# First two memory units side by side by quarters, the next two units' weights in another buffer

### What does this kernel compute?

```python
h = rmsnorm(x, ln_g[l])
proj = h @ w_in[l]                      # a, b, g_v, c_q, c_z, d_*, g_z, g_u by segments
...
m = rmsnorm(mem, mem_norm_g[l])         # mem: 256 x 2048
mk, mv = jnp.split(m @ w_mem_kv[l], 2, axis=-1)   # 4 heads each
scores = jnp.einsum('bshd,bmhd->bhsm', cq, mk) * XA_HEAD_DIM ** -0.5
```

### What was edited?

Memory and weight quarters of units 0 and 1 arrive and are multiplied in turn. The weights of units 2 and 3 are loaded into `ahead`, which lies where the first 8 tiles of `act_hi` are. The upper half of the memory's operand lies in buffers that are idle then (`parts`, `w_lo_t`, `vtok_t`), so that the upper half of `act_lo` takes low parts of x from unit 2 on; x is taken upper half first. The x rows are squared ahead of the memory's, whose scales are applied behind the units on g_v. There are 10 warm-up matmuls where there were 6.

```diff
+X_ORDER = [*range(KT // 2, KT), *range(KT // 2)]
+X_HI = {1: range(0, 3), 2: range(3, 6), 3: range(6, 9), 4: range(9, 12), 5: range(12, 14), 6: range(14, 16)}
+X_LO = {2: range(0, 2), 3: range(2, 4), 4: range(4, 6), 5: range(6, 8)}
+ROW_ORDER = [2, 3, 4, 5, 0, 1]
+ROW_AT = {4: 0, 5: 1, 6: 2}
...
+        with ExitStack() as shared:
+            ahead = shared.enter_context(nc.sbuf_tensor("ahead", [P, 8 * S], F32))
         act_hi = sb("act_hi", [P, KT * S], F32R)
...
+        def memory(k):
+            if k < KT // 2:
+                return act_lo[:, k * S:(k + 1) * S]
+            j = k - KT // 2
+            if j < 4:
+                return parts[:, j * S:(j + 1) * S]
+            t, j = (w_lo_t, j - 4) if j < 6 else (vtok_t, j - 6)
+            return t[:, j * S:(j + 1) * S]
+        def weights(u):
+            if isinstance(u, int) and u in (2, 3):
+                return ahead[:, (u - 2) * 4 * S:(u - 1) * 4 * S]
+            return raw[u % 2][:, :]
...
@@ sync
                 sp.dma_start(raw[0][:, c], w[0][:, c]).then_inc(sem[f"early_in{q}"], 16)
-                sp.dma_start(MEMRAW[:, m], memT[:, m]).then_inc(sem[f"early_in{q}" if q else "par_in"], 16)
-            load(1, 1)
-            with sp.Fori(0, (U_END - 3) // 2) as i:
+                sp.dma_start(MEMRAW[:, m], memT[:, m]).then_inc(sem[f"mem_in{q}" if q else "par_in"], 16)
+                sp.dma_start(raw[1][:, c], w[1][:, c]).then_inc(sem[f"early_in{q}" if q else "next_in"], 16)
+            for u in (2, 3):
+                sp.wait_ge(sem["hi"], 2 * u - 2)
+                sp.dma_start(weights(u), w[u]).then_inc(sem["early_in1" if u % 2 else "next_in"], 16)
+            sp.wait_ge(sem["hi"], 8)
+            sp.wait_ge(sem["lo"], 8)
+            load(4, 0)
+            load(5, 1)
+            with sp.Fori(2, (U_END - 3) // 2) as i:
@@ gpsimd
             pool.wait_ge(sem["early_in3"], 32)
-            for q in range(4):
+            for q in (2, 3, 0, 1):
...
-            for t in range(MT):
-                pool.dma_start(ROWS[t], rows_in[t]).then_inc(sem[f"slot_in{t}"], 16)
-            for t in range(MT, MT + XT):
-                pool.wait_ge(sem["row_sq"], t - 1)
-                pool.dma_start(ROWS[t % 2], rows_in[t]).then_inc(sem[f"slot_in{t % 2}"], 16)
+            for i in range(MT + XT):
+                if i >= 2:
+                    pool.wait_ge(sem["row_sq"], i - 1)
+                pool.dma_start(ROWS[i % 2], rows_in[ROW_ORDER[i]]).then_inc(sem[f"slot_in{i % 2}"], 16)
@@ scalar
                 A(w_hi[0][:, c], raw[0][:, c], ACT.Copy).then_inc(sem["hi"], 1)
+                act.wait_ge(*((sem[f"mem_in{q}"], 16) if q else (sem["par_in"], 32)))
+                for k in range(4 * q, 4 * q + 4):
+                    A(memory(k)[:, 0:MEM], MEMRAW[:, k * MEM:(k + 1) * MEM], ACT.Copy,
+                      scale=par[:, C_MEM + k:C_MEM + k + 1]).then_inc(sem["act_hi"], 1)
                 if q == 0:
-                    act.wait_ge(sem["par_in"], 32)
...
-            hi(1, 1)
+                    act.wait_ge(sem["next_in"], 16)
+                A(w_hi[1][:, c], raw[1][:, c], ACT.Copy).then_inc(sem["hi"], 1)
...
+            row_squares(XT - 1)
             act.wait_ge(sem["cst_in"], 16)
+            row_scales(MT, MT + XT, XT)
...
+            for i in range(XT, MT + XT):
+                row_squares(i)
+            row_scales(0, MT, MT + XT)
@@ vector
+                dve.wait_ge(sem["hi"], 2 * q + 2)
+                V.tensor_tensor(w_lo[1][:, c], raw[1][:, c], w_hi[1][:, c].bitcast(F32), ALU.subtract).then_inc(sem["lo"], 1)
-            lo(1, 1)
...
                 if u == 7:
-                    dve.wait_ge(sem["mem_free"], 1)
-                    for k in range(KT // 2):
-                        x_low(k)
+                    for i in range(KT // 2, KT):
+                        if i % 4 == 0:
+                            dve.wait_ge(sem["tiles"], i // 4 - 1)
+                        x_low(i)
...
                 if u < 6:
                     lo(u + 2, u % 2)
+                    for i in X_LO.get(u, ()):
+                        x_low(i)
...
-            for k in range(KT // 2, KT):
-                x_low(k)
@@ tensor
-            for _ in range(6):
+            for _ in range(10):
                 mm(pb[0][:, 0:MEM], WARM[:, 0:P], WARM[:, 0:MEM])
-            for u in range(8):
+            for q in range(4):
+                mem_gemm(0, [q])
+                mem_gemm(1, [q])
+            for u in range(2, 8):
                 mem_gemm(u)
...
-            mm(pb[5][:, 0:MEM], C["ones"], DIAG[:, 0:MT * P]).then_inc(sem["mr_ps"], 1)
...
+            pe.wait_ge(sem["diag"], 2)
+            mm(pb[5][:, 0:MEM], C["ones"], DIAG[:, 0:MT * P]).then_inc(sem["x_ps"], 1)
```

More of the change, by code:

```diff
@@ L36 @@
 U_END = U_O2 + KT
-X_HI = {1: range(0, 3), 2: range(3, 6), 3: range(6, 8), 4: range(8, 11), 5: range(11, 13), 6: range(13, 16)}
+X_ORDER = [*range(KT // 2, KT), *range(KT // 2)]
+X_HI = {1: range(0, 3), 2: range(3, 6), 3: range(6, 9), 4: range(9, 12), 5: range(12, 14), 6: range(14, 16)}
+X_LO = {2: range(0, 2), 3: range(2, 4), 4: range(4, 6), 5: range(6, 8)}
 MT, XT = 2, 4
-ROW_AT = {3: 0, 4: 1, 5: 2, 6: 3}
+ROW_ORDER = [2, 3, 4, 5, 0, 1]
+ROW_AT = {4: 0, 5: 1, 6: 2}
 M1 = XA + DN
@@ L211, in build @@
         names = """consts_in cst_in par_in tile_in0 tile_in1 tile_in2 tile_in3 early_in0 early_in1 early_in2 early_in3 w_in0 w_in1 hi lo unit evac act_hi act_lo tiles
-            mem_free row_sq diag mr_ps x_ps x_r
-            mv_tok mv_ps mixed
+            mem_in1 mem_in2 mem_in3 next_in row_sq diag x_ps x_r
+            mixed
             dve_steps act_steps
@@ L344, in hi @@
             def hi(u, slot):
-                act.wait_ge(sem[f"w_in{slot}"], 8 * u + 8 * slot)
-                if not isinstance(u, int) or u >= 2:
-                    act.wait_ge(sem["unit"], u - 1)
+                if isinstance(u, int) and u < 4:
+                    act.wait_ge(*((sem["early_in1"], 48) if slot else (sem["next_in"], 32)))
+                else:
+                    act.wait_ge(sem[f"w_in{slot}"], 8 * u - (16 + 8 * slot))
+                act.wait_ge(sem["unit"], u - 1)
+                src = weights(u) if isinstance(u, int) else raw[slot]
                 for q in range(4):
                     c = slice(q * S, (q + 1) * S)
-                    A(w_hi[slot][:, c], raw[slot][:, c], ACT.Copy).then_inc(sem["hi"], 1)
+                    A(w_hi[slot][:, c], src[:, c], ACT.Copy).then_inc(sem["hi"], 1)
             def packed_hi():
-                act.wait_ge(sem["w_in0"], 8 * U_AB)
+                act.wait_ge(sem["w_in0"], 8 * U_AB - 16)
                 act.wait_ge(sem["unit"], U_AB - 1)
@@ L391, in _, with row_squares, row_scales @@
                 A(w_hi[0][:, c], raw[0][:, c], ACT.Copy).then_inc(sem["hi"], 1)
+                act.wait_ge(*((sem[f"mem_in{q}"], 16) if q else (sem["par_in"], 32)))
+                for k in range(4 * q, 4 * q + 4):
+                    A(memory(k)[:, 0:MEM], MEMRAW[:, k * MEM:(k + 1) * MEM], ACT.Copy,
+                      scale=par[:, C_MEM + k:C_MEM + k + 1]).then_inc(sem["act_hi"], 1)
                 if q == 0:
-                    act.wait_ge(sem["par_in"], 32)
-                for k in range(4 * q, 4 * q + 4):
-                    A(act_lo[:, k * S:k * S + MEM], MEMRAW[:, k * MEM:(k + 1) * MEM], ACT.Copy,
-                      scale=par[:, C_MEM + k:C_MEM + k + 1]).then_inc(sem["act_hi"], 1)
-            hi(1, 1)
-            def row_squares(t):
-                act.wait_ge(sem[f"slot_in{t % 2}"], 16 * (t // 2) + 16)
-                A(ROWS[t % 2], ROWS[t % 2], ACT.Square, accum_out=RCOL[:, t:t + 1]).then_inc(sem["row_sq"], 1)
+                    act.wait_ge(sem["next_in"], 16)
+                A(w_hi[1][:, c], raw[1][:, c], ACT.Copy).then_inc(sem["hi"], 1)
+            def row_squares(i):
+                t = ROW_ORDER[i]
+                act.wait_ge(sem[f"slot_in{i % 2}"], 16 * (i // 2) + 16)
+                A(ROWS[i % 2], ROWS[i % 2], ACT.Square, accum_out=RCOL[:, t:t + 1]).then_inc(sem["row_sq"], 1)
+            def row_scales(t0, t1, n):
+                act.wait_ge(sem["row_sq"], n)
+                r = RCOL[:, t0:t1]
+                st.then(A(r, r, ACT.Ln, bias=eps[:, 0:1], scale=1.0 / D))
+                st.then(A(r, r, ACT.Exp, scale=-0.5))
+                for t in range(t0, t1):
+                    ins = A(blk(DIAG, t), C["ident"], ACT.Copy, scale=RCOL[:, t:t + 1])
+                ins.then_inc(sem["diag"], 1)
             for u in range(7):
@@ L407, in _ @@
                     hi(u + 2, u % 2)
-                for k in X_HI.get(u, ()):
+                for i in X_HI.get(u, ()):
+                    k = X_ORDER[i]
                     if k % 4 == 0:
@@ L415, in _ @@
             hi(U_AB + 1, (U_AB + 1) % 2)
[L416 to L420, removed]
+            row_squares(XT - 1)
             act.wait_ge(sem["cst_in"], 16)
-            for t in range(MT + XT):
```

(62 more changed lines are left out.)

### What does the profiler show before the change?

The page is one execution under the profiler, slowest core; times in us unless marked ns, Lnnn a source line. Parts: engine busy times, 40 slices in busy tenths (PEclk is TensorE's granted clock), DMA queues, the critical chain, the costliest instruction groups (busy, mean ns, idle before and its releaser), DMA issues.

```text
span 1953.3 us, 27683 instructions
## 1 busy us (share of the span) xinstructions
PE 1937.4 (99%) x9214; PEld 1607.0 (82%) x9214; DVE 1141.6 (58%) x2151; ACT 835.8 (43%) x1635; POOL 111.3 (6%) x170
## 2 busy tenths in 40 slices
PE   8999999999999999999999999999999999999999
PEld 6788788888888888888888888888888888888887
DVE  5655577887777865734555464645454545456332
ACT  5643344444444434533444353535353535354211
POOL 1100010111110110010000000000000000000010
PEclk9999999999999999999999999999999999999999
DMA  9522221322322312344422222222222222223341
GB/s 356 217 107 86 76 76 69 93 75 77 95 72 68 97 65 97 110 149 141 144 97 93 86 91 86 86 91 70 107 70 93 79 91 86 92 86 119 130 160 65
DMA packets 33402, 202.50 MB, mean 104 GB/s; under 512 B 4528, under 2 KB 4656, under 8 KB 12624
## 3 DMA queue, kind: packets, MB, share of 16 engines
q1 hardware_dynamic: 23616, 166.73, 23.8%
q0 software_dynamic: 9600, 35.10, 6.5%
q10 hardware_dynamic: 144, 0.10, 0.0%
HBM read 193.50 MB, written 8.42 MB: 103 GB/s over the span
## 4 chain that ended last, share of the span: by engine, by line
PE 94%; DMA 3%; DVE 2%; ACT 1%; issue 0%; SPq 0%; POOL 0%; DVEq 0%; ACTq 0%
PE gemm L1376 81%; PE pb L1376 11%; PE pb L1379 2%; DMA raw<-in_w 1%; DMA scratch<-in_rows_in 1%; DVE w_lo L738 0%; DVE act_lo L747 0%; DMA scratch<-in_memT 0%; ACT w_hi L352 0%; ACT scratch L401 0%; DVE act_lo L760 0%; DVE scratch L932 0%; DVE w_lo L757 0%; ACT act_hi L411 0%; ACT scratch L423 0%
## 5 line engine op out<-in xcount | busy, mean ns | idle before, releaser
L1376 PE MATMUL gemm<-act_lo,w_hi 128*128 128x512 f32 x2512 | 976.1, 391 | 6.7 <-DVE act_lo L760 3.3
L1376 PE MATMUL gemm<-act_hi,w_hi 128*128 128x512 f32 x2384 | 953.4, 400 | 1.3 <-DVE act_lo L769 1.1
L1376 PE MATMUL gemm<-act_hi,w_lo 128*128 128x512 f32 x2368 | 924.5, 390 | 0.0
L1376 PEld LDWEIGHTS gemm<-act_lo,w_hi 128*128 128x128 f32 x2512 | 473.4, 188 | 100.7 <-issue 9.5
L1376 PEld LDWEIGHTS gemm<-act_hi,w_hi 128*128 128x128 f32 x2384 | 448.3, 188 | 92.1 <-issue 7.2
L1376 PEld LDWEIGHTS gemm<-act_hi,w_lo 128*128 128x128 f32 x2368 | 444.4, 188 | 95.7
L352 ACT ACTIVATE w_hi<-raw 128x512 fp32r<-128x512 f32 x620 | 339.1, 618 | 410.3 <-PE gemm L1376 394.1
L738 DVE TENSOR_TENSOR w_lo<-raw,w_hi 128x512 fp32r<-128x512 f32 x620 | 396.5, 696 | 141.0 <-ACT w_hi L352 139.2
L1376 PEld LDWEIGHTS pb<-scratch 128*128 128x128 f32 (+1 forms) x892 | 128.7, 190 | 29.0 <-DVE scratch L1091 6.0
L1376 PE MATMUL pb<-scratch 128*128 128x128 f32 (+4 forms) x892 | 136.6, 279 | 2.0 <-DVE scratch L753 1.7
L1234 DVE SCALAR_TENSOR_TENSOR scratch<-gemm,scratch 128x512 f32<-128x512 f32 x24 | 16.6, 692 | 150.1 <-PE gemm L1376 149.8
(11 more groups left out here) (242 smaller groups left out, 1492.6 us busy)
## 6 DMA issues: line engine op xcount, KB each, us to landing
raw<-in_w SPq DMA_DIRECT2D x156, 1024.0 KB, 4.8
scratch<-in_rows_in POOLq DMA_DIRECT2D x6, 1024.0 KB, 9.1
big<-in_xT POOLq DMA_DIRECT2D x4, 1024.0 KB, 14.1
scratch<-rows POOLq DMA_DIRECT2D x16, 256.0 KB, 6.3
scratch<-in_xT POOLq DMA_DIRECT2D x16, 256.0 KB, 3.1
x<-big POOLq DMA_DIRECT2D x16, 256.0 KB, 2.3
scratch<-x POOLq DMA_DIRECT2D x16, 256.0 KB, 4.0
outT<-scratch POOLq DMA_DIRECT2D x16, 256.0 KB, 3.6
```

The lines of the kernel that those rows point to most:

```text
L1376: return nc.tensor.matmul(out, a, b, start=start, stop=stop, skip_group_check=skip)
```

### What were the times without the change?

| | us |
|---|---|
| median of 3 runs | 1953.34 (1953.31 to 1953.82) |
| profiled execution, its own time | 1954.91 |
| its span | 1953.3 |
| TensorE busy | 1937.4 (99% of the span) |
| VectorE busy | 1141.6 (58%) |
| ScalarE busy | 835.8 (43%) |
| chain that ended last | TensorE 94%, DMA 3%, VectorE 2%, ScalarE 1% |

### What was expected?

TensorE was taken to bound the kernel from about 81 us on; ahead of that, 16 us lost less 3.5 us remaining gives 12.5 us, so 1953.3 becomes 1941 us, with 1936 to 1948 in 8 of 10 cases.

### Faster or slower?

The kernel needs nearly the same time, 0.31% less.

| | before | changed |
|---|---|---|
| median of 8 runs, us | 1953.74 | 1947.47 |
| lowest to highest, us | 1952.71 to 1954.10 | 1947.12 to 1948.63 |
| span of the profiled execution, us | 1953.3 | 1946.1 |

The ratio is 0.9969, 95% interval 0.9959 to 0.9979: 6.3 us faster, where 12.3 us was forecast (1941 us, range to 1948). The median lies just inside the forecast range, but the gain is only half of what was forecast.

What follows compares the result with a forecast made beforehand.

Steps and rivals of the forecast that it cites:

- The main cause: Ahead of 81 us, where TensorE waits: the change takes away its pauses, half clock and waits for x's low parts and row squares.
- 16 us lost in the opening: First memory matmul to step 5 of the first unit on x: 72.2 us, of which 56 us are work.
- 3.5 us that remain: Opening of the changed kernel: about 1.5 us of splitting ahead of unit 2 and 2 us for weights 4 and 5.
- nothing paid back later: From about 81 us on TensorE bounds the kernel, so the whole gain must come from the first 81 us.
- 56 us of work: Opening: eight memory units 44 us, 47 full-width matmuls 10.8 us, side products 1 us.
- 2 us of waits at units 4 and 5: Behind unit 2: 2 us for weights 4 and 5, since the DMA engines are full up to 45 us.
- The rest: Opening: units 0 and 1 end near 20 us, unit 2 starts near 21.5 at full clock, only x's rows precede step 5.

### Why the gain was half of the forecast

The kernel became 6.3 us faster (1953.74 to 1947.47 us) because TensorE reaches the first step behind the side products, step 5 of the first unit on x, at 71.28 instead of 80.94 us; 2.3 us of these 9.7 are paid back in the stretch behind it.

*The main cause holds.* Two parts make nearly all of the gain. Unit 2 starts at 22.27 instead of 26.26 us, and with the weights of units 2 and 3 back in the usual buffers it started at 29.12 us, at half clock, and the kernel took 1955.1 us, no faster than before. And half of x's low parts are ready ahead of unit 8, so that unit 8 and the first five steps of unit 9 take 10.92 instead of 15.62 us; with these low parts made as late as before, and all else of the change kept, the kernel took 1951.5 us, and the stretch 14.8 us to the side products. These two losses, 7.8 and 3.7 us, are more than the 6.3 gained, so they are not shares of it: each takes back one part out of a change whose parts lean on each other. The new order of the rows is such a part. In the kernel before TensorE waited for x's diagonals until 78.51 us, so by that row low parts made early would have gained next to nothing there without it. No run took back that order, or the four more warm-up matmuls, by itself.

*Three terms of the forecast's sum failed.* The sum was 16 us lost in the opening, less 3.5 us that remain, 12.5 us of gain, and nothing paid back later. The loss was 14.1 to 14.9 us, what remained was 5.1 to 5.9 us, and 2.3 us were paid back. The last, which the forecast put at nothing, is as large as either of the others.

*The 16 us that the opening was said to lose.* They were the 72.2 us from the first memory matmul to step 5, less 56 us of work. The work is more. The side products were taken at 1 us and take 2.43. A memory unit was taken at 5.5 us, from 29 matmuls counted in the 5 us window from 30 us on; one of these had begun ahead of it, at 29.69 us. Units 3 and 4 of the kernel before take 5.65 us each (33.50, 39.15 and 44.80 us are the starts), and with unit 0 taken whole and then unit 1, units without a wait took 5.55 (27.06 to 32.61 us); what makes that difference no run shows. Eight units are then 44.4 to 45.2 us and not 44. The 47 matmuls of full width take 10.92, close to the forecast's 10.8. The first memory matmul begins at 8.29 us; the one at 8.72, which was taken for it, is the third. With units of 5.55 us the kernel before lost 72.65 - 44.4 - 10.92 - 2.43 = 14.9 us, with units of 5.65 us 14.1.

*The 3.5 us of waits and splitting that were to remain.* By the same units 71.28 - 8.29 - 44.4 - 10.92 - 1.73 = 5.9 us did, or 5.1. Ahead of unit 2 the forecast had 1.5 us; from 8.29 to 22.27 us are 2.7 to 2.9 more than two units. Behind it the forecast had 2 us of waits at units 4 and 5; the six units took 36.36 us, 2.5 to 3.1 more than their work, and the idle times stand at units 6 and 7, 1.70 and 0.34 us. Unit 6's weights could be asked for only at 35.5 us, once unit 4's were split, and these had landed at 32.1 us, 11.7 us after they were asked for. Unit 6's then landed at 45.1 us beside a busy second queue. The waits also take most of what the side by side order is worth: with unit 0 taken whole and then unit 1, unit 2 began 4.8 us later, but no weights were waited for behind it, the side products began 1.6 us later, and the kernel took 1948.79 us, 1.4 more by the ratios. The Trainium skill, in DMA: Bandwidth & Descriptors, section Queues, rings and completion order, says that each DMA engine takes turns between the queues that have work for it. The trace agrees that neither queue waits for the other to end: 2.73 MB on GpSimd's and 1.32 MB on SyncE's in the 9.8 us up to 45.1 us, in which unit 6's weights travelled, though not in equal parts.

*A term was left out: what the moved work costs at its new place.* The forecast looked for no difference behind the opening. The squares and scales of the memory's two tiles of rows moved behind the gates' exponents. There they keep ScalarE busy from 83.5 to 88.6 us, unit 11's high parts start at 88.59, VectorE, which makes the low parts ahead of taking out unit 9's sums, is late with those, and TensorE waits 1.50 us at 92.39 us. With the squares moved into 6.4 us that ScalarE idled through earlier, that wait was gone, the stretch from step 5 to the same later matmul took 67.60 instead of 69.40 us (67.12 in the kernel before), and the kernel took 1946.16 us, 1.4 less by the ratios. So the squares cost 1.8 us. The other 0.5 us is mostly the side product on the memory's diagonal, which takes 0.43 us at its new place and took 0.70 in the opening. Together 2.3 us.

*The rest held.* VectorE's splitting of both units ended at 20.3 us (forecast near 20), unit 2 began at 22.27 (21.5), TensorE's clock stayed at full speed, and x's diagonals were ready ahead of step 5. With units of 5.55 us, the forecast 12.5 us less 1.1 for what was lost, less 2.4 for what remains, plus 0.7 of side product in the opening gives the 9.7 us of step 5; the 2.3 us paid back make it 7.4, where the spans give 7.2 and the medians 6.3. The last 0.9 us lies mostly in the profiled execution of the kernel before, which took 1954.91 us, 1.2 above its median. The range reached to 1948 us, and that 1947.47 lies inside it owes more to its width than to the sum.

### What carries over to other kernels?

Price a unit by the distance from its start to the next one's where TensorE runs without a wait, not by a count in a window, and add up all pieces of a stretch: a loss that is the difference of two large sums takes their whole error. When work is moved off one path, look at what its engine does at the new place for the units behind; an engine's idle time just ahead of a wait for a transfer is the free place. A second pair of buffers pays where a load that starts beside another busy queue travels 9 us, and it pays up to the next load that still has to start late.

### What did the runs show of the hardware?

A 1 MB load of weights took 9.6 us beside GpSimd's queue, and 8.9 us with 1.5 MB less waiting in that queue; it landed at 45.1 us in both, and in both the other queue was busy until then. Each is one execution.

With the weights of units 2 and 3 in the usual buffers TensorE, idle for 6.76 us ahead of unit 2, was granted 0.50 of full speed (1.2 GHz) from 30 to 35 us and 0.97 in the next 5 us. In the kernel before, behind a wait of 3.32 us, it was granted 0.69 over 25 to 30 us. With unit 0 taken whole, waits of 2.24 and 1.08 us with eight matmuls between them came ahead of 0.50 over 15 to 20 us. A wait of 1.70 us in the changed kernel, behind 22 us of matmuls, cost no clock: 1.00 over 45 to 50 us. The Trainium skill, in TensorE: Matmul & The Clock Gate, section What's actually happening, names just these two levels, 1.2 and 2.4 GHz; the stretches at 0.50 and 1.00 agree.

Of a stretch that VectorE had made 3.9 us longer, TensorE's timeline showed 0.56 us as idle time. Where another engine feeds each step just a little too slowly, the profile's busy time of TensorE stays full and only the length of the stretch tells.
